# Five of eight activation fills at each layer end: split into high and low part in one pair of operations instead of two

**Trace summary.** The page is one execution under the profiler, slowest core; times in us unless marked ns, Lnnn a source line. Parts: engine busy times, 40 slices in busy tenths (PEclk is TensorE's granted clock), DMA queues, the critical chain, the costliest instruction groups (busy, mean ns, idle before and its releaser), DMA issues.

```text
span 2336.1 us, 28515 instructions
## 1 busy us (share of the span) xinstructions
PE 2251.9 (96%) x10033; PEld 1817.7 (78%) x10033; DVE 1681.1 (72%) x1814; ACT 1084.2 (46%) x1342; POOL 139.9 (6%) x249
## 2 busy tenths in 40 slices
PE   4489999999999999999999999999999999999998
PEld 2147788888888887888888888887888888888887
DVE  4668889788887898777676767677877555555557
ACT  2324554544544545444454444555553453453454
POOL 0000000100100100001000001000100000000000
PEclk9689999999999999999999999999999999999999
DMA  9999989998998977888766887876997776776774
GB/s 400 415 413 393 339 297 328 364 367 277 368 334 292 362 281 231 303 264 275 246 233 215 299 260 244 273 239 202 333 359 248 235 230 195 226 232 191 232 228 152
DMA packets 276674, 664.21 MB, mean 284 GB/s; under 512 B 21768, under 2 KB 22200, under 8 KB 269632
## 3 DMA queue, kind: packets, MB, share of 16 engines
q1 hardware_dynamic: 260320, 611.92, 75.8%
q0 software_dynamic: 15328, 49.87, 6.2%
q10 hardware_dynamic: 896, 0.75, 0.1%
HBM read 638.30 MB, written 24.14 MB: 284 GB/s over the span
## 4 chain that ended last, share of the span: by engine, by line
PE 88%; DMA 2%; DVE 2%; ACT 1%; issue 0%; POOLq 0%; POOL 0%; SPq 0%; DVEq 0%; ACTq 0%
PE acc L701 86%; DMA raw<-in_mlp_w 2%; PE acc L1122 1%; DVE w_lo L1601 1%; PE score_ps L1109 0%; ACT w_hi L1173 0%; DVE ada_acc L1607 0%; PE score_ps L908 0%; PE tb L848 0%; DVE ev L1903 0%; PE tb L983 0%; DVE x L1907 0%; DVE scratch L1773 0%; DVE scratch L1768 0%; PE mod_ps L856 0%
## 5 line engine op out<-in xcount | busy, mean ns | idle before, releaser
L1601 DVE TENSOR_TENSOR w_lo<-raw,w_hi 128x1024 fp32r<-128x1024 f32 x775 | 943.3, 1223 | 558.6 <-ACT w_hi L1173 555.5
L1173 ACT ACTIVATE w_hi<-raw 128x1024 fp32r<-128x1024 f32 x775 | 821.8, 1061 | 1094.8 <-PE acc L701 971.5
L701 PE MATMUL acc<-w_hi,h_lo 128*128 128x512 f32 x1788 | 698.5, 391 | 2.6 <-issue 1.6
L701 PE MATMUL acc<-w_hi,h_hi 128*128 128x512 f32 x1788 | 695.8, 389 | 0.0
L701 PE MATMUL acc<-w_lo,h_hi 128*128 128x512 f32 x1788 | 695.8, 389 | 0.0
L701 PE MATMUL acc<-w_hi,a_lo 128*128 128x512 f32 x1308 | 511.6, 391 | 0.4 <-DVE w_lo L1601 0.4
L701 PE MATMUL acc<-w_lo,a_hi 128*128 128x512 f32 x1308 | 510.3, 390 | 0.0
L701 PE MATMUL acc<-w_hi,a_hi 128*128 128x512 f32 x1308 | 510.0, 390 | 0.0
L701 PEld LDWEIGHTS acc<-w_hi,h_lo 128*128 128x128 f32 x1788 | 335.7, 188 | 75.1 <-issue 4.1
L701 PEld LDWEIGHTS acc<-w_hi,h_hi 128*128 128x128 f32 x1788 | 335.7, 188 | 70.0
L701 PEld LDWEIGHTS acc<-w_lo,h_hi 128*128 128x128 f32 x1788 | 335.8, 188 | 68.5
(11 more groups left out here) (216 smaller groups left out, 912.9 us busy)
## 6 DMA issues: line engine op xcount, KB each, us to landing
raw<-in_mlp_w SPq DMA_DIRECT2D x512, 512.0 KB, 5.1
ada_raw<-in_ada_w SPq DMA_DIRECT2D x248, 512.0 KB, 6.6
raw<-in_ret_w_in SPq DMA_DIRECT2D x192, 512.0 KB, 4.6
ada_early_h<-in_ada_w SPq DMA_DIRECT2D x32, 1024.0 KB, 13.4
raw<-in_ret_w_out SPq DMA_DIRECT2D x64, 512.0 KB, 4.4
ada_raw<-in_ada_w SPq DMA_DIRECT2D x16, 1024.0 KB, 12.5
square_blocks<-ev POOLq DMA_DIRECT2D x112, 128.0 KB, 4.8
ev<-square_blocks POOLq DMA_DIRECT2D x28, 512.0 KB, 6.4
```

The costliest lines, as they stand in the source:

```text
L701: mm = nc.tensor.matmul(acc[pair][t][:], l[:, CK * c + j, tok], w[:, slot, j, :], start=first and j == 0 and i == 0, stop=last and j == CK ...
L1173: nc.scalar.activation(w_hi[:, o % RING], raw[:, o % RING], ACT.Copy).then_inc(hi_ready, 1)
L1601: nc.vector.tensor_tensor(w_lo[:, o % RING], raw[:, o % RING], w_hi[:, o % RING].bitcast(F32), ALU.subtract).then_inc(lo_ready, 1)
```

**Timings so far.**

| what | value |
|---|---|
| time, median of 3 runs (lowest to highest) | 2337.22 us (2337.05 to 2338.13) |
| span of the profiled execution | 2336.1 us |
| TensorE matmuls busy (PE) | 2251.9 us, 96% |
| VectorE busy (DVE) | 1681.1 us, 72% |
| ScalarE busy (ACT) | 1084.2 us, 46% |
| low part of one weight chunk, VectorE (L1601) | 1223 ns, 775 times |
| high part of one weight chunk, ScalarE (L1173) | 1061 ns, 775 times |
| cast of a half fill (L1855), VectorE, in the timeline | 0.28 to 0.29 us |
| subtraction of a half fill (L1857), VectorE | 426 ns median, 32 times |

**Reference program.**

```python
h = modulate(rmsnorm(x, norm_g[i, 0]), shift_t, scale_t)
y = pool_mixer(h, ...) if i % 2 == 0 else retention(h, ...)
x = x + gate_t[:, None, :] * y
h = modulate(rmsnorm(x, norm_g[i, 1]), shift_m, scale_m)
x = x + gate_m[:, None, :] * sq_relu_mlp(h, mlp_w1[i], mlp_w2[i])
...
return rmsnorm(x, final_g)
```

**Modification.** Fills 3 to 7 are each split by one cast and one subtraction over 128 x 512 elements, where two casts and two subtractions over 128 x 256 each stood; each operation adds 2 to its semaphore. Fills 0 to 2 stay as they were. The scaling of the last block of x stands ahead of the split of fill 4 instead of behind it. In the next unit's loop the split of fill 6 stands behind step 1 (its halves stood behind steps 0 and 1), the split of fill 7 behind step 3 (its halves stood ahead of step 2 and behind step 3).

```diff
             def split_fill(i):
-                split_part(i, 0)
-                split_part(i, 1)
+                t, f = FILLS[i]
+                k = slice(4 * f, 4 * f + 4)
+                tok = slice(t * P, (t + 1) * P)
+                dve.wait_ge(h32_done, 2 * n.n["XS"] + 2 * i + 2)
+                nc.vector.tensor_copy(h_hi[:, k, tok], hfill[f % 2]).then_inc(hhi_done, 2)
+                dve.wait_ge(hhi_done, n.n["HT"] + 2 * i + 2)
+                nc.vector.tensor_tensor(h_lo[:, k, tok], hfill[f % 2], h_hi[:, k, tok].bitcast(F32),
+                                        ALU.subtract).then_inc(h_ready, 2)
+                if i == 7:
+                    n.add(XS=2 * 4, HT=2 * CH)
...
                 split_fill(3)
+                scale_x(7)
                 split_fill(4)
-                scale_x(7)
                 split_fill(5)
...
# at both layer ends, in the loop of the next unit
-                                hooks = {0: [lambda: split_part(6, 0)], 1: [lambda: split_part(6, 1)],
-                                         3: [lambda: split_part(7, 1)]}
-                                before = {2: [lambda: split_part(7, 0)]}
+                                hooks = {1: [lambda: split_fill(6)], 3: [lambda: split_fill(7)]}
```

**Effect.** About level: a run takes 0.20% more time than it did.

The changed kernel took 2341.85 us (median of 13 runs, 2340.10 to 2344.11) against 2337.22 us before (13 runs, 2336.49 to 2338.40): 4.6 us more, a ratio of 1.0020 with a 95% interval of 1.0013 to 1.0028, that is 3.0 to 6.5 us. The profiled execution of after has a span of 2338.3 us and took 2340.10 us, the fastest of the 13; so its profile shows less than the median difference.

The account below looks back on a forecast made before the run. The prediction took TensorE to set the end, with little of VectorE's 3 us saving reaching it. Waits for fill 6 of 1.4 and 2.1 us, 3.5 us on the time before, gave 2340.7 us, range 2338.4 to 2342.8.

Parts of the forecast that it names:

- The terms of the sum: TensorE's predicted waits for fill 6 ahead of the fifth chunk: about 1.4 us at the first layer end, 2.1 at the second.
- the 3.5 us: TensorE's predicted waits for fill 6 at both layer ends together, with nothing later having slack to recover them.
- the side with the chance of 0.84: Whole kernel: the time after the change stays within 0.2% of before, given a chance of 0.84.

Follow-up runs that it names:

- the longest waits: Against the changed kernel, the single pair of fill 6 moved one step later, behind the low part of the third weight chunk: 2346.80 us, ratio 1.0037.

**Why the prediction was right, and where it was 1.1 us short.**

The change made the kernel 4.6 us slower (2341.85 against 2337.22 us). The main cause: TensorE waits at the fifth weight chunk of the unit behind each layer end, because the activations of fill 6, which used to be split in halves around the second chunk's low part, are now split in one pair behind it. In the profile after, the chunk starts 1.42 us late at the first layer end and 2.10 us late at the second. With fills 6 and 7 put back alone the kernel took 2337.33 us, that of before (2337.82 us in the same session); with only those two fills changed it took 2343.30 us.

Point by point:

- That TensorE sets the end and VectorE's saving does not reach it: right. VectorE's busy time fell by 1.1 us, and the kernel that has only the three earlier fills merged took 2337.33 us, ratio 1.0000 (0.9991 to 1.0009). The saving itself, put at 0.3 us for each fill and 3 us in all, was too large: four operations of 1.43 us together became two of 1.12 us, but operations on VectorE overlap a little, and from the cast to the next operation a fill went from 1.33 to 1.14 us, about 0.2 us. The Trainium skill, "VectorE: DVE Perf Modes", in its section on the TRN2 errata, gives (N + 151)/0.96 ns for a float32 tensor_tensor add of N elements, and 691 ns measured at 512; an estimate by this formula is 424 ns at 256. The trace agrees, for the subtractions here, with 693 and 426 ns. By the formula, merging two subtractions saves one fixed part, an estimate of 157 ns; the rows give 2 x 426 - 693 = 159 ns.
- That the count at the fifth chunk is now reached only by the whole of fill 6, and that the split stands behind the second chunk's low part: right, and both count. With fill 6 in halves at the new place the kernel took 2340.02 us (2.2 us more than before, late starts 0.97 and 1.63 us); with the single pair ahead of that low part it took 2340.62 us (2.8 us more, late starts of 1.1 us at each layer end and a third of 0.9 us, at the chunk that takes fill 7).
- The terms of the sum, 1.4 and 2.1 us: right, measured 1.42 and 2.10 us. ScalarE did pace the start: the second chunk's low part began 0.03 us behind its high part, after VectorE had sat idle 0.26 us.
- That fill 7 arrives about a microsecond early: right. In the profile after it was ready at 914.86 and 1649.05, 1.6 and 1.1 us ahead of the first matmul that takes it, and there is no third wait.
- That nothing gives the 3.5 us back: right. From the first layer end to the last matmul the profile after lost 3.4 us.

The predicted time, 2340.7 us, lies 1.1 us under the median of 2341.85 us, and inside the range. The 1.1 us are not clear of noise: the measured difference has an interval of 3.0 to 6.5 us, and the predicted 3.5 us lie in it. The ratio of 1.0020 lies just on the edge of "within 0.2%", and its interval (1.0013 to 1.0028) reaches over both sides, so that the time came out on the side with the chance of 0.84 is luck in part. The fastest executions fit the sum better than the medians do. They are 3.6 us apart (2340.10 against 2336.49 us) where the late starts make 3.5 us. Likewise (the fastest of 11 runs against the fastest of 33 of the kernel before) halves at the new place cost 2.6 us for late starts of 2.6 us, the pair ahead of the low part 3.0 for 3.0 us, fills 6 and 7 alone 3.6 for 3.8 us, and the three earlier fills alone nothing.

What the sum left out is that a wait can cost more than its own length. In five of the eight profiles TensorE's granted clock falls to half for some 3.4 us in a layer end, behind a wait of TensorE. In three of the five it falls behind the waits with which every layer end opens; the kernel before has these too, so such falls need no change. Behind the new wait it fell in the kernel with only fills 6 and 7 merged, where nine matmuls took 3.64 us in place of 2.05 us, and behind both new waits where they were made longer still (3.1 and 3.2 us); that kernel took 8.8 us more than before for 6.3 us of late starts. Neither of the two profiles of the change itself shows a fall behind its new waits. Of the timed runs the record has the span and the mean granted clock. Of the 13 runs of the change the shortest span (2338.3 us) has 0.987 and the longest (2342.1 us) 0.984. A mean of 0.985 or less stands in 2 of these 13 runs, in 3 of 11 with only fills 6 and 7 merged and in 3 of 5 with the longest waits, but in none of 41 runs of the kernel before and none of 33 of the three other kernels, whose waits at the fifth chunk are shorter or absent. This speaks for falls behind the longer waits in some of the timed runs. It does not show them, because the mean also takes in low clock in the first 175 us, which differs from run to run; so how much of the 1.1 us is theirs, and how much is noise, stays open.

**What to carry to other kernels.**

When two half operations become one, look at who waits for the first half: the time saved was about 0.2 us for each fill on an engine with time to spare, and the release of the engine that sets the end came 1.4 and 2.1 us later. Read the margin of each release from the trace of before (here 0.25 us) and merge only where it is larger than the delay; fills 3 to 5 could be merged at no cost that was measured, fill 6 could not. A wait that is new on the busiest engine may cost more than its length, so price it with a margin above. Where medians differ by more than the waits explain, compare the fastest executions as well: here they came within 0.2 us of the late starts in all kernels but the one with the two waits of over 3 us.

**What the runs showed of the hardware.**

TensorE's granted clock moved between 1.00 and 0.50 (2.4 and 1.2 GHz) in the middle of a stream of matmuls that had run for hundreds of microseconds. It fell behind waits of very different lengths: a wait of 3 us at the fifth chunk in the kernel with the longest waits, 2.0 us of idle in the one with only fills 6 and 7 changed, and the 0.3 to 0.8 us waits that open every layer end in three others, one of them the kernel without any new wait. The same waits passed without a fall in other profiles, even of the same program. The spacing of 128x512 matmuls was 0.427 us at the lower level and 0.228 us at the upper one. The Trainium skill, "TensorE: Matmul & The Clock Gate", says in "What's actually happening" that the clock took these two levels only in the kernels measured there; the rows here agree. It also says that the number of slow matmuls at the start of a kernel varies from run to run. Here the start varied as well (the profiles have low clock in different stretches between 60 and 175 us), and so did whether the clock fell in the middle of the kernel.
